# Attention probabilities summed in quarters of a head: partial sums split between GpSimd and VectorE

## What was changed

GpSimd now adds the probabilities of units 0 to 3 of a head in three additions into one buffer (`p_first`), and VectorE those of units 4 to 7 into another (`p_last`). TensorE sums each of the two by a matmul with ones: two sums a head in place of four, the first behind the head's last values matmul, the second in the next head (or at the end). The inverse of the sums goes to SBUF (`o_inv`) instead of back to PSUM, the second inverse and the scaling come later in VectorE's order, GpSimd's `head_low` comes ahead of its additions, and some loads for the next stage are issued under other conditions.

```diff
--- before.py
+++ after.py
@@ -204,8 +204,8 @@
         ks = [parts(37840, T), parts(41936, T)]
         yT_at = mem(5072, 4, T)
         p_at = mem(43984, 4, T)
-        p_pair = [mem(28624, T), mem(27600, T)]
-        o_raw = mem(30672, 2, HALF)
+        p_first, p_last = mem(27600, T), mem(29648, T)
+        o_raw, o_inv = mem(30672, 2, HALF), mem(52176, 2, HALF)
 
         wout_in = mem(48080, 2, D)
         wout = [parts(at, D) for at in (19408, 21456, 976, 33744, 3024, 35792)] + [qs[0], ks[0]]
@@ -266,7 +266,7 @@
         s_qkp = sem("head_split_pool")
         s_qk, s_nm, s_exp, s_tr = sem("scores_psum"), sem("neg_max"), sem("exp_done"), sem("max_turned")
         s_k1, s_max = sem("key_ones"), sem("rough_scores_psum")
-        s_pa, s_sum, s_oi = sem("probs_added"), sem("prob_sums"), sem("sums_inverse")
+        s_pa, s_da, s_sum, s_oi = sem("first_probs_added"), sem("last_probs_added"), sem("prob_sums"), sem("sums_inverse")
         s_mr, s_pv, s_ot, s_ov = sem("max_row"), sem("pv_psum"), sem("o_copied"), sem("o_done")
         s_on = sem("o_scale")
         s_yh, s_yl = sem("mixer_high"), sem("mixer_split")
@@ -482,14 +482,13 @@
                 if k >= 2:
                     sp.wait_ge(s_wol, k - 1)
                 sp.dma_start(wout_in[:, k % 2, :], A["w_out"][0, P * k:P * k + P, :]).then_inc(s_wo[k % 2], 16)
-            sp.wait_ge(s_sum, 4 * NH - 4)
+            sp.wait_ge(s_exp, TT * (NH - 1))
             for dst, src in ((gin, A["ln_in_g"]), (bin_, A["ln_in_b"])):
                 sp.dma_start(dst, src.partition_broadcast(P)).then_inc(s_gb, 16)
+            sp.dma_start(xres[:, 0, :], xh_tok[:, 0, :]).then_inc(s_xh[0], 16)
+            sp.wait_ge(s_gb, 32)
+            sp.wait_ge(s_sum, 2 * NH)
             sp.dma_start(xres[:, 1, :], xh_tok[:, 1, :]).then_inc(s_xh[1], 16)
-            sp.wait_ge(s_gb, 32)
-            sp.wait_ge(s_sum, 4 * NH - 1)
-            sp.dma_start(xres[:, 0, :], xh_tok[:, 0, :]).then_inc(s_xh[0], 16)
-            sp.wait_ge(s_sum, 4 * NH)
             for dst, src in ((gmix, A["ln_mix_g"][0]), (bmix, A["ln_mix_b"][0])):
                 sp.dma_start(dst, src.partition_broadcast(P)).then_inc(s_gb, 16)
             sp.wait_ge(s_ov, N_OUT + 4)
@@ -573,25 +572,26 @@
                     _, lo, hi = ks[h % 2]
                     pool.tensor_tensor(lo[0:DV, :], k_at[h // 4][:, h % 4, :], hi[0:DV, :], ALU.subtract).then_inc(s_qkp, 1)
 
-            def add_pair(q):
-
-                pool.wait_ge(s_exp, 2 * q + 2)
-                if q >= 2:
-                    pool.wait_ge(s_sum, q - 1)
-                b = 2 * (q % 2)
-                pool.tensor_tensor(p_pair[q % 2], p_at[:, b, :], p_at[:, b + 1, :], ALU.add).then_inc(s_pa, 1)
+            def add_probs(h, i):
+
+                pool.wait_ge(s_exp, TT * h + i + 2)
+                if i == 0 and h:
+                    pool.wait_ge(s_sum, 2 * h - 1)
+                if i:
+                    pool.wait_ge(s_pa, 3 * h + i)
+                first = p_at[:, 0, :] if i == 0 else p_first
+                pool.tensor_tensor(p_first, first, p_at[:, i + 1, :], ALU.add).then_inc(s_pa, 1)
 
             for h in range(NH):
+                if h and h + 1 < NH:
+                    head_low(h + 1, 0)
+                    head_low(h + 1, 1)
+                for i in range(3):
+                    add_probs(h, i)
                 if h == 0:
-                    add_pair(0)
-                    add_pair(1)
                     head_low(1, 0)
                     head_low(1, 1)
                 for n in range(TT * h, TT * h + TT):
-                    if n % 2 == 0 and n >= 4:
-                        add_pair(n // 2)
-                    if h and h + 1 < NH and n % TT in (1, 3):
-                        head_low(h + 1, n % TT // 2)
                     if n in WOUT_AT:
                         k = WOUT_AT.index(n)
                         _, lo, hi = wout[k]
@@ -885,7 +885,10 @@
                 act.wait_ge(s_qk, n + 1)
                 if n >= 4:
                     act.wait_ge(s_pv, n - 3)
-                    act.wait_ge(s_pa, n // 2 - 1)
+                    if kb >= 4:
+                        act.wait_ge(s_pa, 3 * h + max(kb - 4, 1))
+                    else:
+                        act.wait_ge(s_da, 3 * h - 3 + max(kb, 1))
                 a(p_at[:, n % 4, :], bank(2 * (n % 2), 2), ACT.Exp).then_inc(s_exp, 1)
 
             def key_ones(slot):
@@ -1437,15 +1440,17 @@
                              start=(kb == 0), stop=(kb == TT - 1))
                 ins.then_inc(s_pv, 1)
 
-            def sum_pair(q):
-
-                h, m = divmod(q, 4)
-                pe.wait_ge(s_pa, q + 1)
-                if h and m == 0:
-                    pe.wait_ge(s_ov, 2 * h)
+            def sum_probs(h, part):
+
+                if part == 0:
+                    pe.wait_ge(s_pa, 3 * h + 3)
+                    if h:
+                        pe.wait_ge(s_oi, 2 * h)
+                else:
+                    pe.wait_ge(s_da, 3 * h + 3)
                 for j in range(2):
-                    ins = mm(bank(7, 1, DV * j, DV * j + DV), ones[:, 0:DV], p_pair[q % 2][:, HALF * j:HALF * j + HALF],
-                             start=(m == 0), stop=(m == 3))
+                    ins = mm(bank(7, 1, DV * j, DV * j + DV), ones[:, 0:DV], (p_first, p_last)[part][:, HALF * j:HALF * j + HALF],
+                             start=(part == 0), stop=(part == 1))
                 ins.then_inc(s_sum, 1)
 
             scores(0)
@@ -1463,22 +1468,18 @@
                             for qt in slots.get((m, i), ()):
                                 rough_next(h + 1, qt)
                         if m == 0 and h:
-                            sum_pair(4 * h - 1)
+                            sum_probs(h - 1, 1)
                     elif more:
                         max_turn(h + 1)
-                    if m == 2:
-                        sum_pair(4 * h)
-                        sum_pair(4 * h + 1)
-                    if m == 3:
-                        sum_pair(4 * h + 2)
                     pv(n)
                     pv(n + 1)
                     for qt in slots.get((m, 2), ()):
                         rough_next(h + 1, qt)
+                sum_probs(h, 0)
                 if more:
                     scores(TT * h + TT)
                     scores(TT * h + TT + 1)
-            sum_pair(4 * NH - 1)
+            sum_probs(NH - 1, 1)
 
             def x1_turn(i):
 
@@ -1528,7 +1529,7 @@
                     x1_turn(i - 1)
                 pe.wait_ge(s_sq, SUMS + i + 1)
                 if i == 0:
-                    pe.wait_ge(s_ov, N_OUT + 4)
+                    pe.wait_ge(s_oi, 2 * NH)
                 else:
                     pe.wait_ge(s_rsd, ROOTS + i)
                 for c in range(4):
@@ -1954,8 +1955,8 @@
 
                 cols = slice(256 * c, 256 * c + 256)
                 if c == 0:
-                    v.wait_ge(s_sum, 4 * h + 4)
-                v.reciprocal(bank(7)[:, cols], bank(7)[:, cols]).then_inc(s_oi, 1)
+                    v.wait_ge(s_sum, 2 * h + 2)
+                v.reciprocal(o_inv[:, h % 2, cols], bank(7)[:, cols]).then_inc(s_oi, 1)
 
             def o_scale(h, j, c0, c1):
 
@@ -1963,11 +1964,18 @@
                 v.wait_ge(s_oi, 2 * h + (c1 + 255) // 256)
                 half = slice(DV * j, DV * j + DV)
                 tt(yT_at[DV * (h % 2):DV * (h % 2) + DV, h // 2, HALF * j + c0:HALF * j + c1], o_raw[half, h % 2, c0:c1],
-                   bank(7, 1, DV * j, DV * j + DV)[:, c0:c1], ALU.mult).then_inc(s_ov, 1)
+                   o_inv[half, h % 2, c0:c1], ALU.mult).then_inc(s_ov, 1)
+
+            def add_probs(h, i):
+
+                v.wait_ge(s_exp, TT * h + i + 6)
+                if i:
+                    v.wait_ge(s_da, 3 * h + i)
+                first = p_at[:, 0, :] if i == 0 else p_last
+                tt(p_last, first, p_at[:, i + 1, :], ALU.add).then_inc(s_da, 1)
 
             for h in range(NH):
-                more = h + 1 < NH
-                slots = (ROUGH_AT if h else ROUGH_AT_0) if more else {}
+                slots = (ROUGH_AT if h else ROUGH_AT_0) if h + 1 < NH else {}
                 if h == 0:
                     rotary_low(1)
                 for m in range(3):
@@ -1976,12 +1984,16 @@
                             row_max(h + 1, qt, 4)
                         if h and (m, i) == (0, 1):
                             sums_inverse(h - 1, 0)
-                        if h and (m, i) == (0, 2):
+                        if h and (m, i) == (1, 1):
                             sums_inverse(h - 1, 1)
-                        if h and m == 1 and i < 2:
-                            o_scale(h - 1, i, 0, HALF)
-                if more:
+                add_probs(h, 0)
+                if h + 1 < NH:
                     max_rows(h + 1)
+                add_probs(h, 1)
+                add_probs(h, 2)
+                if h:
+                    for j in range(2):
+                        o_scale(h - 1, j, 0, HALF)
```

## The program it belongs to

```python
def attend(blk):                       # 8 heads of width 64, 1024 queries, 1024 keys
    qn, qr = blk
    s = jnp.einsum("bqhd,bkhd->bhqk", qn, k_nope) + jnp.einsum("bqhr,bkr->bhqk", qr, k_rope)
    p = jax.nn.softmax(s.astype(F32) * scale, axis=-1).astype(v.dtype)
    return jnp.einsum("bhqk,bkhd->bqhd", p, v)
...
y = jnp.concatenate([_rms_norm(y_hy, gn[:g0]), _rms_norm(y_lr, gn[g0:g1]), _rms_norm(y_at, gn[g1:])], axis=-1)
x = _layer_norm(alpha * x + y @ w_out[l], ln_mix_g[l], ln_mix_b[l])
```

## Where the time went without the edit

| | us |
|---|---|
| median of 3 runs | 1594.67 |
| range | 1594.43 to 1595.41 |
| the profiled execution's own time | 1594.43 |
| its span in the trace | 1592.6 |
| PE busy over the span | 1498.9 (94%) |
| VectorE (DVE) busy | 1001.0 (63%) |
| ScalarE (ACT) busy | 713.0 (45%) |
| GpSimd (POOL) busy | 428.8 (27%) |

### Profiler output for the unedited kernel

How to read it: one execution, slowest core, us unless ns; L and a number is a source line. 1 busy time by engine, 2 the same in 40 slices (tenths; PEclk the granted TensorE clock), 3 DMA queues, 4 the chain that set the end, 5 groups by cost and what they waited for, 6 DMA issues and landing times.

```text
span 1592.6 us, 15772 instructions
## 1 busy us (share of the span) xinstructions
PE 1498.9 (94%) x5862; PEld 997.4 (63%) x5862; DVE 1001.0 (63%) x998; ACT 713.0 (45%) x688; POOL 428.8 (27%) x217
## 2 busy tenths in 40 slices
PE   6999999999999999999989980899999999999997
PEld 3444587844344444555448870788888888888774
DVE  4533235432733563645535558699998999998886
ACT  3310000035512115344432431577777777777673
POOL 0031000000011004577893414022332222332204
PEclk9999999999999999999999985899999999999998
DMA  9311130206000000000122339699999999999994
GB/s 322 122 53 53 49 110 1 56 7 141 26 0 1 0 0 27 1 14 14 40 94 79 120 127 386 219 365 378 378 379 367 379 378 378 378 379 372 373 381 199
DMA packets 152886, 284.46 MB, mean 179 GB/s; under 512 B 25300, under 2 KB 35874, under 8 KB 152835
## 3 DMA queue, kind: packets, MB, share of 16 engines
q1 hardware_dynamic: 147219, 263.32, 46.4%
q0 software_dynamic: 4464, 16.25, 3.9%
q10 hardware_dynamic: 1152, 4.19, 0.6%
HBM read 259.10 MB, written 24.64 MB: 178 GB/s over the span
## 4 chain that ended last, share of the span: by engine, by line
PE 83%; DVE 8%; DMA 4%; ACT 2%; issue 2%; POOL 1%; SPq 0%; POOLq 0%; DVEq 0%; ACTq 0%
PE psum L1143 14%; PE psum L1601 9%; PE psum L1603 9%; PE psum L1602 9%; PE psum L1374 4%; PE psum L1236 3%; PE psum L1124 3%; DMA arena<-in_exp_w_down 3%; PE psum L1436 3%; PE psum L1344 2%; PE psum L1089 2%; PE psum L1512 2%; PE psum L1447 2%; PE psum L1514 2%; PE psum L1252 2%; PE psum L1251 2%
## 5 line engine op out<-in xcount | busy, mean ns | idle before, releaser
L2098 DVE TENSOR_TENSOR split_at<-arena,split_at 128x2048 fp32r<-128x2048 f32 x188 | 427.5, 2290 | 61.6 <-ACT split_at L1005 60.6
L1005 ACT ACTIVATE split_at<-arena 128x2048 fp32r<-128x2048 f32 x192 | 367.7, 1916 | 68.6 <-PE psum L1603 53.8
L1601 PE MATMUL psum<-split_at,split_at 128*128 128x512 f32 x768 | 306.3, 399 | 1.4 <-DVE split_at L2104 1.4
L1603 PE MATMUL psum<-split_at,split_at 128*128 128x512 f32 x768 | 300.7, 392 | 0.0
L1602 PE MATMUL psum<-split_at,split_at 128*128 128x512 f32 x768 | 299.9, 390 | 0.0
L1143 PE MATMUL psum<-arena 128*128 128x512 f32 x512 | 224.7, 594 | 1.4 <-DVE arena L1858 1.4
L1143 PEld LDWEIGHTS psum<-arena 128*128 128x128 f32 x512 | 96.1, 190 | 124.0 <-issue 123.9
L1603 PEld LDWEIGHTS psum<-split_at,split_at 128*128 128x128 f32 x768 | 144.7, 188 | 31.3
L1601 PEld LDWEIGHTS psum<-split_at,split_at 128*128 128x128 f32 x768 | 145.0, 189 | 29.8 <-DVE split_at L2104 1.8
L1602 PEld LDWEIGHTS psum<-split_at,split_at 128*128 128x128 f32 x768 | 145.1, 189 | 28.4
L639 POOL COPY arena<-arena 128x1 uint32 (+1 forms) x14 | 28.3, 2018 | 360.1 <-DVE arena L2132 360.1
(11 more groups left out here) (302 smaller groups left out, 2232.7 us busy)
## 6 DMA issues: line engine op xcount, KB each, us to landing
arena<-in_exp_w_gate SPq DMA_DIRECT2D x64, 1024.0 KB, 14.3
arena<-in_exp_w_up SPq DMA_DIRECT2D x64, 1024.0 KB, 14.2
arena<-in_exp_w_down SPq DMA_DIRECT2D x64, 1024.0 KB, 14.3
arena<-in_w_in SPq DMA_DIRECT2D x9, 1024.0 KB, 8.4
arena<-in_x SPq DMA_DIRECT2D x8, 512.0 KB, 6.5
xhat_scratch<-arena SPq DMA_DIRECT2D x8, 512.0 KB, 10.0
arena<-in_w_out SPq DMA_DIRECT2D x8, 512.0 KB, 3.5
arena<-xhat_scratch SPq DMA_DIRECT2D x8, 512.0 KB, 4.7
```

The source lines that it names most:

```text
L1005: a(flat(wsplit[c % WS][0]), wraw[:, c], ACT.Copy).then_inc(s_whi, 1)
L1601: mm(bank(out_bank), src[0][:, k, :], whi[:, k % 4, :], start=(k == 0), stop=False)
L1603: ins = mm(bank(out_bank), src[1][:, k, :], whi[:, k % 4, :], start=False, stop=(k == KT - 1))
L2098: tt(flat(lo), wraw[:, c], flat(hi), ALU.subtract).then_inc(s_wlo, 1)
```

## Measured

The kernel now needs 1.3% more time.

The kernel went from 1595.04 to 1615.41 us (medians of 4 runs each), a ratio of 1.0126 with a 95% interval of 1.0108 to 1.0143: 20.4 us slower where 20 us faster was forecast. The span of the profiled execution is 1614.9 us.

A forecast was written before the change was run, and what follows sets the result against it. TensorE was taken to bound the steady heads. Savings of 13.2 us in the first seven heads and 7.1 us in the last, together 20.3 us, took 1594.7 to 1574.4 us; predicted 1574.5, range 1568 to 1583 us.

The forecast's parts named there:

- No new wait of any size on TensorE: Steady heads: VectorE's three added additions, 3.5 us a head, leave it idle 9 us in 27, so TensorE waits no more.
- TensorE bounds attention, and two sums fewer a head save 0.94 us each: First seven heads: TensorE busy 26.40 of 27 us; 14 sums fewer at 0.94 us save 13.2 us.
- The last head gains 7.1 us: End of attention: TensorE done at about 821.2 instead of 828.29, as VectorE closes the sum soon after the last exponential.
- The sum: The forecast's reckoning for the last head: last weight piece ready at about 820, TensorE done at about 821.2, 7.1 us earlier.
- The strongest way to the other side: VectorE's additions and longer queue delay 56 row maxima by 0.5 us each, 28 us: about 1602 us; slower given chance 0.03.

## Looking back

### Why the prediction was wrong

**The main cause.** In the changed kernel VectorE ends a head with three additions and two scalings, all with both operands in SBUF, and in five of the heads four of them (two additions, two scalings) run beside GpSimd's own operations on SBUF. There they take two to four times as long: a scaling 2.78 us in place of 0.68, a pair of additions 5.37 us in place of 2.55. TensorE needs the row maximum that stands behind this block and waits about 4.9 us for it each time, at the start of the head that follows, 24.6 us in all. After each of these waits it runs for 6.2 to 6.5 us at half the full clock, which costs about 15 us more. When GpSimd was made to wait until the block had passed, with all the work kept, the kernel fell from 1615.41 to 1575.54 us: a loss of 40 us stood against a gain of 20.

**No new wait of any size on TensorE: the step that failed.** The prediction drew this from a VectorE addition of 1024 columns at 1.15 us, 3.5 us a head, and from the idle time that this left VectorE (9 us in a stretch of 27). The figure was half of what a subtraction of 2048 columns takes in the experts' stage (2290 ns). An addition with GpSimd idle does take 1.22 to 1.28 us, but the two that ran beside GpSimd took 5.37 us together. The prediction looked only at how much time each engine had left over, not at whether their operations could run at the same time. In place of no wait the runs showed 24.6 us of waits and about 15 us of lower clock.

**The scaling was not priced at all.** Moving the inverse from PSUM to SBUF looked neutral. Beside one and the same GpSimd subtraction a scaling took 0.69 us with the inverse in PSUM and 2.35 us with it in SBUF, in two kernels that differ in this alone. The row maxima, which read PSUM only, took 1.16 to 1.23 us throughout, before the change and after it.

The Trainium skill, "SBUF — State Buffer", section "Who interferes with whom", states this as a rule: "A DVE instruction with two SBUF inputs contends with a GpSimd instruction that reads SBUF", while one with at most one SBUF input outside the two-port modes does not. The trace agrees in both halves: 2.35 against 0.69 us for the scaling.

The Trainium skill, "SBUF — State Buffer", section "Summary: rules for kernel authors", has the second of two such operations wait until the first has finished. The trace fits this: a scaling that began 0.57 us after a GpSimd subtraction of 2.37 us ended 0.55 us after its end. The loss fell nearly all on VectorE: three GpSimd additions in a row took 7.4 us alone and 8.0 us beside the scalings.

**TensorE bounds attention, and two sums fewer a head save 0.94 us each: right, a little large.** From the turning of the first head's maxima to that of the last, the kernel before took 200.1 us. With the scaling and its inverse put back as before the change, and the sums still split, this stretch took 187.9 us: 12.2 less for 14 sums, 0.87 each, where the forecast was 13.2. With GpSimd made to wait it took 185.0 us, 15.1 less; the other 3 us go with six short waits of about 0.6 us for row maxima, which the first of the two has and the second, with the second inverse and the scaling later in VectorE's order, has not. So part of what that variant gains was not forecast, and that its time (1575.54 us) lies near the forecast of 1574.5 is in part luck.

**The last head gains 7.1 us: right in kind, a little large.** The stretch from the last turning to the output projection went from 32.3 to 26.6 us, 5.7 less. The sum had let the last piece of weights be ready before TensorE. In fact GpSimd began its additions only after the second exponential of the last head and worked through them and two pieces in series until 848.70, so that TensorE waited 1.9 us for the weights. The last piece, beside VectorE's last additions, took 6.7 us where the one ahead of it took 5.3: here the meeting of the two engines cost GpSimd.

**The strongest way to the other side: the right place, the wrong reason.** It named row maxima that come late because VectorE's queue is longer, and cost 0.5 us at each of 56, for 1602 us. The waits came instead as one of about 5 us at the start of five heads, behind the block. With GpSimd held back the block was as long in instructions and cost TensorE nothing, so the length of the queue was not it.

**The clock was left out.** In the 5 us behind a wait of 4.83 us TensorE's granted clock was 0.50, the lower level of 1.2 GHz. Its next pieces took 1.22, 1.91 and 3.36 us, 6.5 in all, where the same pieces at the full level (2.4 GHz) take 0.66, 1.01 and 1.72 us, 3.4 in all. The same pieces behind all five waits took 32.0 us in place of 17.0: 15 us beside the 24.6 us of waiting, 39.6 together. That is the difference between the seven heads of the changed kernel (224.7 us) and those with GpSimd held back (185.0). The kernel before already had a sign of it: its closing sum, behind a wait of 4.7 us, took 1.80 us where another took 1.03. In the five kernels that were run to find the cause, whose longest wait for a row maximum is 1.3 us, the clock stayed at 1.00 from 622 to 784 us. The Trainium skill, "TensorE: Matmul & The Clock Gate", advises in "Why this matters for your kernels" to leave no gap of some microseconds between bursts of matmuls; the trace agrees, with a lower clock behind each of the five waits.

How the 40 us split between the scalings and the additions can be told only in part. With the scalings back in PSUM and in their old place, and the additions still slowed, the kernel took 1577.32 us, 1.8 us more than the fastest variant. With GpSimd's additions alone held back, so that the scalings ran at their normal duration and VectorE's additions were still slowed, it took 1579.78 us, 4.2 us more. Both lie within the range that was forecast (1568 to 1583 us). So slowed additions alone cost 2 to 4 us, and it is additions and scalings in series that exceed what TensorE can bear and bring down its clock. Slowed scalings at the end of the head beside additions of normal duration were not run. The 1.5 us that the changed kernel lost ahead of the first turning of the maxima are not shown to be its own: in the five kernels of the experiments, which have the same code there, this turning lay between 595.6 and 597.5 us.

### What to carry to other kernels

Before work is shared out between VectorE and GpSimd, lay their operations side by side in time. An addition or multiplication of VectorE that reads two operands from SBUF is to be counted as the GpSimd operation beside it as well; here one with an operand left in PSUM was not slowed. For such operations the idle shares of the two engines can't be spent at the same moment, and a wait that makes GpSimd start later (12.6 us of waits in one of the runs) can make the kernel faster, there by 36 us. What stands in series ahead of the operation that TensorE needs is to be priced at its slowed duration, since a wait of some 5 us is paid a second time in the clock.

### What the runs showed of the hardware that was not expected

- A VectorE multiplication of 64 x 512 took 0.69 us beside a GpSimd subtraction with one operand in PSUM and 2.35 us with both in SBUF; two such in series beside GpSimd additions took 5.62 us.
- GpSimd gave up little beside the scalings: three additions of 1024 columns in a row took 7.4 us alone and 8.0 us there. Beside VectorE's additions of 1024 columns it gave up more: its subtractions for the next head's queries and keys (`head_low`) went from 2.38 to 3.3 us.
- Behind waits of 4.76 to 5.08 us TensorE's matmuls took about twice as long for 6.2 to 6.5 us; waits of up to 1.3 us for row maxima left the granted clock at 1.00. In between it went both ways: behind a wait of 1.9 us for weights at the start of the output projection the clock of the next 5 us was 0.66 in two kernels, and behind waits of 2.0 and 2.1 us at the same place it was 1.00 in two others.
